# The query projection of the PEER layer with its two high-part products in one 512-column matmul

### Which function is being tuned?

```python
def peer(h, wq, k1, k2, u, v):
    t = h.reshape(-1, d)                                   # 256 x 2048
    q = (t @ wq).reshape(T, PEER_HEADS, 2, PEER_KEY_DIM // 2)
    s1 = jnp.einsum('thd,hnd->thn', q[:, :, 0], k1)
    s2 = jnp.einsum('thd,hnd->thn', q[:, :, 1], k2)
    v1, i1 = lax.top_k(s1, PEER_TOPK)
    v2, i2 = lax.top_k(s2, PEER_TOPK)
    cand = (v1[..., :, None] + v2[..., None, :]).reshape(T, PEER_HEADS, PEER_TOPK * PEER_TOPK)
    sc, pos = lax.top_k(cand, PEER_TOPK)
    ...
```

### What does the change do?

The unit function becomes `paired_unit`: one matmul of 512 columns multiplies a high weight tile with both halves of the activations, the high half's product into columns 0 to 255 of the bank and the low half's into columns 256 to 511; the low weights' product is added to the second half. ScalarE copies the second half to `qT`, and VectorE adds the first half to it, in place, behind the top-16 work of the same pass and ahead of the pass's low part. The bank is now freed by VectorE's add.

```diff
@@ -350,6 +350,7 @@
         resid = sem("resid")
         s_wide = sem("s_wide")
         s_keys = sem("s_keys")
+        q_half = sem("q_half")
         sk_done = sem("sk_done")
         sk_copied = sem("sk_copied")
         sm_dve = sem("sm_dve")
@@ -917,7 +918,7 @@
                                        .rearrange("p (a n) -> p a n", a=2), ACT.Copy).then_inc(sk_copied, 1)
                 if s < 16:
                     eng.wait_ge(mm_done, UNIT0["wq"] + s + 1)
-                    eng.activation(qT[:, s, :], bank[s % 4][:, 0:T], ACT.Copy).then_inc(bank_free, 1)
+                    eng.activation(qT[:, s, :], bank[s % 4][:, T:2 * T], ACT.Copy).then_inc(q_half, 1)
                     ahead(UNIT0["wq"] + s)
 
 
@@ -1548,6 +1549,8 @@
                         sums(two)
                     best8(k, (key_rows(one) if one is not None else []) + (pair_rows(two) if two is not None else []))
                 if s < 16:
+                    eng.wait_ge(q_half, s + 1)
+                    eng.tensor_tensor(qT[:, s, :], bank[s % 4][:, 0:T], qT[:, s, :], ALU.add).then_inc(bank_free, 1)
                     ahead(UNIT0["wq"] + s)
                 else:
                     fill()
@@ -2363,7 +2366,7 @@
                     last.then_inc(sk_done, 1)
                 if s < 16:
                     eng.wait_ge(bank_free, 4 * ROUND0["wq"] + s + 1)
-                    feature_unit(s, UNIT0["wq"] + s + 1, a1, "ln2" if s == 0 else None, rest_turn if s == 0 else None)
+                    paired_unit(s, UNIT0["wq"] + s + 1, a1_both, "ln2" if s == 0 else None, rest_turn if s == 0 else None)
             feature("u0", 16, a1, c0=G)
 
             def picks_turn():
```

### What does the profiler show before the change?

How to read it: one execution, slowest core, us unless ns; L and a number is a source line. 1 busy time by engine, 2 the same in 40 slices (tenths; PEclk the granted TensorE clock), 3 DMA queues, 4 the chain that set the end, 5 groups by cost and what they waited for, 6 DMA issues and landing times.

```text
span 3031.4 us, 49548 instructions
## 1 busy us (share of the span) xinstructions
PE 2988.8 (99%) x19430; PEld 2798.0 (92%) x19430; DVE 2262.7 (75%) x3252; ACT 1394.2 (46%) x1494; POOL 185.5 (6%) x233
## 2 busy tenths in 40 slices
PE   8999999999999999999999999999999999999998
PEld 8899889999999999999999999999788888888887
DVE  5777559999768888888988877798656646555564
ACT  4464443466435454545454455434445333333333
POOL 1000000020001111111111000000000000000000
PEclk9999999999999999999999999999999999999999
DMA  5434455466668999999999874544444555555554
GB/s 212 179 140 140 153 202 180 171 235 239 246 253 320 360 348 366 350 355 349 356 343 359 319 272 162 195 166 167 155 173 167 186 193 194 191 185 191 194 191 156
DMA packets 102149, 705.60 MB, mean 233 GB/s; under 512 B 13017, under 2 KB 13041, under 8 KB 18465
## 3 DMA queue, kind: packets, MB, share of 16 engines
q1 hardware_dynamic: 78272, 562.07, 50.7%
q0 software_dynamic: 21872, 128.10, 12.0%
q10 hardware_dynamic: 1872, 13.63, 1.1%
HBM read 685.46 MB, written 18.24 MB: 232 GB/s over the span
## 4 chain that ended last, share of the span: by engine, by line
PE 87%; DVE 10%; ACT 1%; issue 1%; DMA 0%; POOL 0%; POOLq 0%; DVEq 0%; ACTq 0%
PE bank L2051 29%; PE bank L2038 16%; PE bank L2095 7%; PE bank L2079 7%; PE bank L2096 7%; PE bank L2002 6%; PE bank L2016 6%; PE bank L2017 6%; DVE raw_lo L1153 2%; DVE pick_a L1614 2%; DVE split L1153 2%; DVE pick_b L1609 1%; PE bank L2164 1%; ACT split L712 1%; DVE got L1709 1%
## 5 line engine op out<-in xcount | busy, mean ns | idle before, releaser
L712 ACT ACTIVATE split<-raw 128x2048 fp32r<-128x2048 f32 x532 | 1018.3, 1914 | 941.2 <-PE bank L2051 448.5
L1153 DVE TENSOR_TENSOR raw_lo<-raw,split 128x2048 fp32r<-128x2048 f32 x292 | 668.6, 2290 | 383.9 <-ACT split L712 382.6
L2051 PE MATMUL bank<-a_both,split 128*128 128x416 f32 (+1 forms) x4096 | 896.6, 364 | 1.7 <-DVE split L1153 1.5
L2051 PEld LDWEIGHTS bank<-a_both,split 128*128 128x128 f32 x4096 | 751.7, 188 | 44.2 <-issue 1.6
L1153 DVE TENSOR_TENSOR split<-raw,split 128x2048 fp32r<-128x2048 f32 x240 | 548.8, 2287 | 55.0 <-ACT split L712 35.0
L2016 PE MATMUL bank<-a_both,split 128*128 128x256 f32 (+1 forms) x1984 | 489.3, 286 | 2.1 <-DVE a_both L1172 2.1
L2017 PE MATMUL bank<-a_both,split 128*128 128x256 f32 (+1 forms) x1984 | 479.1, 281 | 0.0
L2038 PE MATMUL bank<-a_both,split 128*128 128x208 f32 x3072 | 417.1, 272 | 0.0
L2038 PEld LDWEIGHTS bank<-a_both,split 128*128 128x128 f32 x3072 | 395.5, 191 | 0.6
L2016 PEld LDWEIGHTS bank<-a_both,split 128*128 128x128 f32 x1984 | 381.8, 192 | 6.5 <-issue 2.6
L2017 PEld LDWEIGHTS bank<-a_both,split 128*128 128x128 f32 x1984 | 381.7, 192 | 0.6
(11 more groups left out here) (338 smaller groups left out, 2588.2 us busy)
## 6 DMA issues: line engine op xcount, KB each, us to landing
raw<-stream_dram SPq DMA_DIRECT2D x532, 1024.0 KB, 4.8
gates_scratch<-stage ACTq DMA_DIRECT2D x13, 1024.0 KB, 4.3
gbuf<-gates_scratch POOLq DMA_DIRECT2D x30, 416.0 KB, 7.7
x<-x_dram SPq DMA_DIRECT2D x4, 512.0 KB, 6.6
x_scratch<-x POOLq DMA_DIRECT2D x1, 2048.0 KB, 11.0
mem<-mem_dram POOLq DMA_DIRECT2D x1, 2048.0 KB, 9.6
xm<-x_scratch POOLq DMA_DIRECT2D x1, 2048.0 KB, 11.6
out_dram<-x SPq DMA_DIRECT2D x4, 512.0 KB, 3.0
```

What stands on the lines that cost most here:

```text
L712: eng.activation(high(k, is_near(k))[:, :], raw[:, k % RAW, :], ACT.Copy).then_inc(hi_done, 1)
L1153: eng.tensor_tensor(low(k, is_near(k)), raw[:, k % RAW, :], high(k, is_near(k))[:, :].bitcast(F32), ALU.subtract).then_inc(split_done, 1)
L2051: last = mm(o, hi[:, kt * P:kt * P + P], tile(kt), start=kt == 0, stop=False, skip_group_check=True)
```

### How long did it take before?

| what | value |
|---|---|
| median of three executions | 3035.5 us |
| profiled execution, its own time | 3033.47 us |
| its span in the trace | 3031.4 us |
| TensorE busy, share of the span | 2988.8 us, 99% |
| VectorE busy, share of the span | 2262.7 us, 75% |
| VectorE busy from 470 to 480 us, from 510 to 520 us | 9.83 and 9.86 of 10 us |
| TensorE waiting for a low part of VectorE, 530 to 660 us | 3.8 us, 2 times, longest 2.9 |
| TensorE waiting for `pick_a` of VectorE, 530 to 660 us | 2.3 us, 3 times |
| VectorE busy from 660 to 720 us | 60.00 of 60 us |
| granted clock of TensorE over the span | 0.997 |

### What was predicted before the run?

TensorE runs the stage without gaps and VectorE paces soon after; TensorE, 14 us late, regains 3.8 and 2 us of waits, and VectorE is 3.5 to 6 us late: 3035.5 + 4.5 = 3040.0 us, 3032 to 3048 in 8 of 10 cases.

### Did it help?

New time over old: 1.0031, so close to no change.

The median of seven executions is 3046.49 us (3044.42 to 3047.47), against 3035.5 us (3033.97 to 3039.94, seven executions of the kernel before): the ratio is 1.0031 with an interval of [1.0022, 1.0040]. The changed kernel is 11.0 us slower. The profiled execution took 3046.36 us, its span is 3044.3 us, 12.9 us more than before.

A forecast was written before the change was run, and what follows sets the result against it.

The forecast's parts named there:

- the direction: Whole kernel: slower, 3035.5 + 4.5 = 3040.0 us; slower by over 0.2% had a chance of 0.40.
- the gate: Query projection: a head's scores must wait for VectorE's add; the last head's move from 527.59 to about 542.
- within 0.2%: Whole kernel: time within 0.2% of the kernel before, chance 0.53.
- The form saves TensorE 3.2 us: Query projection: 512-column matmuls cut a unit from 5.76 to 5.56 us, 16 x 0.20 = 3.2 us.
- VectorE runs 3.5 us late: Query projection: six of 16 adds vanish in idle time, ten cost 4.5 us, the earlier start gives back about 1.
- The last scores move from 527.6 to about 542, and TensorE idles some 17 us: From mid-stage on: the last unit's add, just ahead of the subtraction at 538.41, holds the scores; TensorE idles some 17 us.
- Most of this is not lost: After the stage: TensorE, 14 us late, skips 3.8 us of u0 waits and 2 us for one-hots; VectorE paces the rest.
- VectorE finds slack and TensorE keeps its 3.2 us: 3032 us: Rival: VectorE takes up its lateness before the one-hot stretch, 3032.3 us; faster by over 0.2% had chance 0.07.
- the giving back: u0 and one-hot stretch: most of TensorE's 14 us lateness returns, since VectorE, 3.5 to 6 us late, paces the one-hots.

### Why the prediction had the direction and the gate right and the size too small

The kernel became 11.0 us slower, 3035.5 to 3046.49 us, ratio 1.0031 [1.0022, 1.0040]; forecast were 3040.0 us, within 3032 to 3048, with "within 0.2%" as the likeliest class, which it left. **The main cause is that each head's scores on TensorE now wait for an add on VectorE, which in its program order, behind its top-16 work, stands about 11 us behind TensorE**: 12.8 us of waits, the last 6.6 us, where there were 0.6. With the same 512-column matmuls and 16 adds of the same size at the same place, made on constants, but the bank released by ScalarE's copy, the kernel took 3038.07 us, 1.0004 [0.9995, 1.0013] of the time before. The kernels in one view, the stretch being that from the first query copy to the transposes of the picks; the ratio of the change is to the 3035.5 us, those of the other kernels to 3037.41 or 3036.93 us, measured for the kernel before beside them:

| kernel | 512 columns | VectorE add | scores wait for it | ratio to before | stretch, us |
|---|---|---|---|---|---|
| before | no | no | no | 1 | 186.1 |
| form alone | yes | no | no | 0.9992 [0.9983, 1.0001] | 184.2 |
| add alone, on the kernel before | no | 0.42 us | no | 1.0011 [1.0002, 1.0020] | 188.5 |
| form and add | yes | 0.42 us | no | 1.0004 [0.9995, 1.0013] | 187.8 |
| add of 16 columns | yes | 0.175 us | yes | 1.0027 [1.0015, 1.0038] | 193.6 |
| add a pass ahead in the second half | yes | 0.42 us | yes, a pass earlier | 1.0013 [1.0004, 1.0022] | 190.6 |
| the change | yes | 0.42 us | yes | 1.0031 [1.0022, 1.0040] | 194.7 |

Point by point:

- **The form saves TensorE 3.2 us.** Right in the stage: a unit fell from 5.76 to 5.57 us, 3.0 us over 16. In the groups a matmul of 256 columns takes 120 ns (1.92 / 16) and one of 512 takes 228 ns (3.65 / 16), so a merged pair saves 12 ns. The Trainium skill, "TensorE: Matmul & The Clock Gate", section "Back-to-back issue gap", gives 2.5 ns per matmul beside the columns for an isolated one; by that the estimate for 256 pairs is 0.6 us. The trace does not agree, and the measurement decides. With the form alone the stretch was 1.9 us shorter, so about a third is given back in `u0`. That is not by longer waits for low parts (3.1 us against 3.8) but by more half clock behind one of 2.70 us: the unit behind it takes 8.26 us, with a granted clock of 0.50 from 550 to 554 us, and the unit behind the longest such wait of the kernel before 7.08 us.
- **VectorE runs 3.5 us late.** Right in kind, measured 2.56 us: the add is busy 0.42 us, but the next instruction begins 0.34 us after its start, not 0.45.
- **The last scores move from 527.6 to about 542, and TensorE idles some 17 us.** Right for the scores: 541.20. The 17 us came out as a sum, and partly by luck: TensorE idled 12.8 us, and the rest is half clock, which the prediction did not have: after these waits the granted clock fell to half for a part of the next groups, 0.79 as the mean from 540 to 550 us. From the first query copy to the first low part of `u0` the difference is 15.07 - 0.22 = 14.85 us: 12.2 us more waiting, less 2.9 us for the form over 15 units, leaves 5.5 us, which is about what the lengthened groups add up to (the largest, a 512-column group, took 5.49 us instead of 3.82).
- **Most of this is not lost.** This is the step that failed. The sum took TensorE 14 us late, gave 3.8 us back in `u0` and 2 us in the one-hot stretch of `u1`, and then took off more because that stretch is paced by VectorE, thought only 3.5 to 6 us late: 9.5 us were to come back. In `u0` more came back than forecast, 6.3 us, because the kernel before paid the longest of its waits there with half clock as well. In `u1` nothing came back: TensorE waited 4.1 us for one-hots in the kernel before and 4.1 us in the changed one. VectorE cannot begin its one-hots before TensorE has transposed the picks at the head of `u1`, and that came 8.81 us late. VectorE had already idled for TensorE ahead of that, since the splits that it works on follow TensorE's units: from 590 to 600 us it was busy 9.90 us before the change and 8.26 us after. So it took over TensorE's lateness whole.
- **VectorE finds slack and TensorE keeps its 3.2 us: 3032 us.** This did not come about; it would have needed the release elsewhere, and even then, with form and add, the stretch was 1.7 us longer than before.

So the gate, and where it puts the last scores, stood, and the giving back did not: 14.85 - 6.26 = 8.6 us are left in the stretch, where 4.5 us were forecast, since VectorE's pace in the one-hot stretch starts from TensorE. The median moved by 11.0 us; its interval, 6.7 to 12.1 us, holds the 8.6. Against 3037.41 and 3036.93 us, the two later measurements of the kernel before, the changed kernel is 9.1 and 9.6 us slower, so little is left over. What is, if it is real, was not traced: a later wait behind a gather is 1.5 to 3.8 us long in the seven profiles, one for each kernel.

### What carries over to other kernels?

Before an engine's instruction is made to release a buffer, compare where that engine stands in time with where the releasing one stood: in the kernel before, VectorE was about 11 us behind at the last scores (the subtraction of that pass at 538.41 against scores at 527.59), and with an add of 0.175 us instead of 0.42 TensorE still waited 11.9 us. An engine that is busy throughout and makes its results several units ahead can be far behind in its own program order without anyone waiting, until something is made to wait for its place in that order. And before lateness is counted as absorbed by a stretch that another engine paces, ask whether that engine itself starts from the late one, as VectorE did here.

### What did the runs show of the hardware that was not expected?

- Waits of TensorE of 2.6 and 6.6 us cost more than their length in the changed kernel: around the last one the granted clock was 0.50, that is 1.2 instead of 2.4 GHz, from 538 to 544 us, and groups behind the waits took up to 1.7 us longer (sixteen matmuls of 512 columns 5.49 instead of 3.82 us, a head's scores 2.05 instead of 1.13 us). Behind the wait of 1.05 us the groups kept their length within 0.1 us. In the kernel before, the clock fell in the same way behind a wait of 2.87 us.
- The length of the wait alone did not decide it. With the release left out and the adds made on constants, the clock fell behind a wait of 2.10 us (0.50 from 540 to 542 us) and stayed at 1.00 behind one of 2.88 us (568 to 572 us).
- A VectorE add of two operands, one of them in PSUM, takes 424 ns for 256 columns; with both in SBUF it takes 423 ns. For 16 columns it takes 175 ns: a sixteenth of the columns at two fifths of the time.
